# Level sums and level products of the two halves of the heads, issued alternately head by head

### What does this kernel compute?

```python
def step(state, inp):                      # RWKV-7, one token
    r_t, w_t, k_t, v_t, kk_t, a_t = inp
    sa = jnp.einsum('bhvk,bhk->bhv', state, -kk_t)
    state = (state * w_t[:, :, None, :]
             + sa[..., :, None] * (kk_t * a_t)[..., None, :]
             + v_t[..., :, None] * k_t[..., None, :])
    return state, jnp.einsum('bhvk,bhk->bhv', state, r_t)
...
for i in range(DEPTH):
    h = rms_norm(x, norm_mix_pre[i])
    z = h @ w_in[i]
    y_rwkv = rwkv7_time_mix(...)           # 8 heads of 64, the scan of step
    y_dsa = dsa_attention(...)             # 8 heads, top-256 keys
    mix = jnp.concatenate([y_rwkv, y_dsa], axis=-1).astype(x.dtype) @ w_out[i]
    x = x + rms_norm(mix, norm_mix_post[i])
    ...                                    # feed-forward and gated input embedding
```

### Which lines change?

The waits of products and sums come first; then, for each of the four heads of a half, its sums (of one half) and its products (of the other half) are issued. The increments of the semaphores stay on the last head's last matmul. The turned sums follow as before.

```diff
-            def level_products(h, s, l):
+            def await_products(h, s, l):
                 if l == 0:
 
                     need(pe, level_added[h], LV * s)
...
                     pe.wait_ge(t0_ready[h], s + 1)
                 else:
                     pe.wait_ge(level_added[h], LV * s + l)
-                for hd in range(HH):
-                    for c, (a, b) in enumerate(over):
...
-                last.then_inc(level_x[h], 1)
-
-            def level_sums(h, s, l):
+
+            def product_of(h, s, l, hd):
+                for c, (a, b) in enumerate(over):
+                    if l < LV - 1:
+                        last = pe.matmul(ps_l[h][b, 0, hd, :], mx[h][s % 2][a, c, hd, :], tt[h][s % 2][a, 0, hd, :], start=True, stop=True)
+                    else:
+
+                        last = pe.matmul(ps_l[h][later(b), 0, hd, first], mx[h][s % 2][earlier(a), c, hd, second], tt[h][s % 2][earlier(a), 0, hd, first], start=True, stop=True)
+                if hd == HH - 1:
+                    last.then_inc(level_x[h], 1)
+
+            def await_sums(h, s, l):
                 pe.wait_ge(level_x_copied[h], LV * s + l + 1)
                 need(pe, level_added[h], LV * s + l)
-                for hd in range(HH):
-                    for a, b in over:
...
-                last.then_inc(level_sum[h], 1)
+
+            def sum_of(h, s, l, hd):
+                for a, b in over:
+                    if l < LV - 1:
+                        last = pe.matmul(ps_l[h][b, 1, hd, :], xs[h][b, hd, :], tt[h][s % 2][b, 1, hd, :], start=True, stop=True)
+                    else:
+                        last = pe.matmul(ps_l[h][earlier(b), 1, hd, second], xs[h][later(b), hd, first], tt[h][s % 2][later(b), 1, hd, second], start=True, stop=True)
+                if hd == HH - 1:
+                    last.then_inc(level_sum[h], 1)
 
             def level_sums_turned(h, s, l):
                 if l == LV - 1:
...
                 levels = [(h, s, k) for h, s, k in both if 0 <= s < TILES]
                 for h, s, k in levels:
                     if k % 2:
-                        level_sums(h, s, k // 2)
-                for h, s, k in levels:
-                    if k % 2 == 0:
-                        level_products(h, s, k // 2)
+                        await_sums(h, s, k // 2)
+                    else:
+                        await_products(h, s, k // 2)
+
+                for hd in range(HH):
+                    for h, s, k in levels:
+                        if k % 2:
+                            sum_of(h, s, k // 2, hd)
+                    for h, s, k in levels:
+                        if k % 2 == 0:
+                            product_of(h, s, k // 2, hd)
                 for h, s, k in levels:
                     if k % 2:
                         level_sums_turned(h, s, k // 2)
```

### Where does the old version spend its time?

How to read it: one execution, slowest core, us unless ns; L and a number is a source line. 1 busy time by engine, 2 the same in 40 slices (tenths; PEclk the granted TensorE clock), 3 DMA queues, 4 the chain that set the end, 5 groups by cost and what they waited for, 6 DMA issues and landing times. The chain is left out here.

```text
span 854.9 us, 18331 instructions; the slowest of 8 cores (843.3 to 854.9 us)
## 1 busy us (share of the span) xinstructions
PE 739.9 (87%) x8080; PEld 544.4 (64%) x8080; DVE 479.8 (56%) x727; ACT 303.0 (35%) x482; POOL 174.3 (20%) x114
## 2 busy tenths in 40 slices
PE   2896899988950899999999999999998875998956
PEld 0255776665620379668867887768887644786844
DVE  2643439896596666666643322232233248898883
ACT  2323135342560122222223322332322227675752
POOL 1717214162091000000100000000000003254440
PEclk9558999996985899999999999999998987999977
DMA  8202811514203710012030201001054419899900
GB/s 257 65 5 94 150 30 68 162 45 127 75 25 109 262 52 3 27 30 73 2 125 2 102 2 51 2 2 51 3 167 182 171 56 321 294 330 307 346 3 25
DMA packets 40574, 89.79 MB, mean 105 GB/s; under 512 B 3952, under 2 KB 23824, under 8 KB 35248
## 3 DMA queue, kind: packets, MB, share of 16 engines
q1 hardware_dynamic: 40496, 88.63, 32.3%
HBM read 78.13 MB, written 10.49 MB: 104 GB/s over the span
## 5 line engine op out<-in xcount | busy, mean ns | idle before, releaser
L1416 DVE COPY_PREDICATED inverse_and_transpose<-shape_table_but_identity,ps_level 128x512 f32<-128x512 uint32 (+1 forms) x80 | 53.9, 673 | 111.0 <-PE ps_level L999 94.3
L1126 PE MATMUL acc_after_side_steps<-x_then_h,w_attention 128*128 128x512 f32 x128 | 72.2, 661 | 21.9 <-DMA w_attention<-w_attn 21.2
L1278 ACT ACTIVATE level_product<-ps_level 128x256 f32<-128x256 f32 (+1 forms) x80 | 29.1, 363 | 173.2 <-PE ps_level L975 124.4
L129 PE MATMUL acc<-h_hi,w_hi 128*128 128x512 f32 x160 | 69.5, 434 | 13.0 <-POOL h_lo L459 9.0
L1343 POOL TENSOR_TENSOR state<-state_before_decay,chunk_decays 128x128 f32<-128x128 f32 x32 | 13.8, 432 | 326.6 <-DVE state_before_decay L1435 326.6
L1131 PE MATMUL acc_after_side_steps<-w_attention,x_then_h 128*128 128x128 f32 x512 | 73.1, 287 | 0.0
L131 PE MATMUL acc<-h_lo,w_hi 128*128 128x512 f32 x160 | 66.1, 413 | 0.0
L130 PE MATMUL acc<-h_hi,w_lo 128*128 128x512 f32 x160 | 66.1, 413 | 0.0
L1131 PEld LDWEIGHTS acc_after_side_steps<-w_attention,x_then_h 128*128 128x128 f32 x512 | 61.7, 191 | 4.0
L1690 DVE TENSOR_TENSOR w_lo<-x_then_h,w_hi 128x2048 fp32r<-128x2048 f32 x15 | 49.2, 3310 | 7.7 <-ACT w_hi L1571 7.7
L129 PEld LDWEIGHTS acc<-h_hi,w_hi 128*128 128x128 f32 x160 | 32.0, 200 | 33.4 <-issue 14.5
(11 more groups left out here) (288 smaller groups left out, 1599.6 us busy)
## 6 DMA issues: line engine op xcount, KB each, us to landing
x_then_h<-w_units SPq DMA_DIRECT2D x24, 1024.0 KB, 7.4
w_raw<-w_in SPq DMA_DIRECT2D x19, 512.0 KB, 5.0
w_attention<-w_units SPq DMA_DIRECT2D x9, 1024.0 KB, 8.5
rwkv_factors<-bias_then_factors SPq DMA_DIRECT2D x16, 512.0 KB, 6.3
factors<-rwkv_factors SPq DMA_DIRECT2D x32, 256.0 KB, 4.0
keys<-w_units SPq DMA_DIRECT2D x8, 1024.0 KB, 8.5
w_attention<-w_attn SPq DMA_DIRECT2D x12, 512.0 KB, 5.4
x_then_h<-xT SPq DMA_DIRECT2D x16, 256.0 KB, 9.2
```

Source lines behind the costliest of these rows:

```text
L129: pe.matmul(out, a_hi, b_hi, start=first, stop=False)
L1126: last = pe.matmul(ps_side[:, 0, :], rows, kept.h[:, b, cut[x]], start=(b == 0), stop=(b == KB - 1))
L1416: dve.copy_predicated(tt[h][s % 2][:, x, :, :], region(l + 1, x), ps_l[h][:, x, :, :]).then_inc(level_added[h], 1)
```

### How long did it take before?

| | |
|---|---|
| Median of 3 runs | 855.29 us (855.15 to 859.64) |
| Profiled execution: span of its slowest core (core 1), which is its own time | 854.9 us (all cores 843.3 to 854.9) |
| TensorE (PE) busy | 739.9 us, 87% |
| VectorE (DVE) busy | 479.8 us, 56% |
| ScalarE (ACT) busy | 303.0 us, 35% |
| L987, matmuls of the sums | 1024, 224 ns each on average |
| L975, matmuls of the products | 226 ns each on average |
| L999, matmuls of the turned sums | 220 ns each on average |
| L987, from first to last | 309.8 to 672.7 us |

### What did the forecast say?

TensorE was taken to bound the kernel where the change acts. Gains of 5 us in 64 slots and 5 us in 16 slots without turned sums, taken as 8 us, gave 847.5 us, range 841 to 855.

### What happened to the run time?

Run time went up by 2.6%.

The change makes the kernel slower: 878.88 us median of 4 runs (877.39 to 881.12) against 856.78 us for the kernel before (855.15 to 859.64), a ratio of 1.026 with a 95% interval of 1.023 to 1.029. The forecast was 847.5 us. In most of the experiments some executions ran longer, at a lower granted clock on one die: ratios leave those out, medians include them.

A forecast was written before the change was run, and what follows sets the result against it.

The forecast's parts named there:

- TensorE bounds the stage, so its time in a slot comes off the span, or adds to it: Between 390 and 480 us, TensorE is busy 89.95 of 90 us, so what it saves in a slot shortens the span.
- Sums and products use different quadrants, and four quadrants together take 13 ns a load where two take 27: In a usual slot, sums on diagonal quadrants interleave with products off it: 32 loads in 0.42 us instead of 0.75.
- In the slots at the last level nothing waits, and alternating gives 0.3 us each; small tiles may give less: In 16 slots without turned sums, 0.98 us falls to about 0.65, saving 5 us in all.
- The turned sums wait for the last sum, so of 0.33 us only 0.08 is left in a usual slot: Turned sums start after 0.67 us instead of 0.75: 0.08 us gained in each of 64 slots, 5 us.
- The two waits put ahead are met early: Waits of products and sums, moved ahead of the heads, are met early, as TensorE hardly idles; no size given.
- The strongest way to slower: Turned sums start 0.2 us later, losing 0.12 us in each of 64 slots: 8 us up, 863; slower given 0.06.

### Why was the prediction wrong?

The main cause of the slowdown is that the change makes TensorE change its tile size seven times between sums and products, instead of once, in each of the 30 slots in which one half of the heads is at the last level (32x32 tiles) and the other isn't (64x64 tiles). Each added change costs 0.13 us of TensorE, which bounds this stage; 6 x 0.13 x 30 = 23 us, and the kernel was measured 22 us slower (878.88 against 856.78 us), 20 of them in this stage. Four runs show it. With the alternation kept out of those slots alone the kernel was level with the one before (ratio 0.998); with it only in those slots it had the whole loss (1.028, against 1.026 for the change); with heads taken in twos, so that 2 changes are added and not 6, it had a third (1.008); and with the last level multiplied in full 64x64 tiles, everything alternating, the loss turned into a small gain (0.994).

The prediction reasoned in five steps.

- *TensorE bounds the stage, so its time in a slot comes off the span, or adds to it.* This held: TensorE was busy for 87.33 of 88 us in the middle of the stage after the change, and a stretch of 60 slots grew from 291.3 to 311.0 us.
- *Sums and products use different quadrants, and four quadrants together take 13 ns a load where two take 27.* This held for tiles of one size. The 32 loads of a usual slot start within 0.43 us after the change, 14 ns each, where 0.42 us was forecast. With the turned sums left out, alternating takes 0.62 us for a usual slot where blocks take 0.91 us. The Trainium skill, in "TensorEngine Tiling (Array Packing)", section Tiling Modes, lists four tiles in the 64x64 mode and says that tiles operate independently. The traces agree, with 14 ns a load against 27.
- *In the slots at the last level nothing waits, and alternating gives 0.3 us each; small tiles may give less.* This is the step that failed, and it decided the sign. It treated a 32x32 part as a small quadrant that could run beside a 64x64 one. The traces show that it doesn't: the loads of the two sizes never overlap, each group's begin 0.04 to 0.08 us after the other's have ended, and the slot with sums at the last level went from 0.98 to 1.77 us instead of to 0.65. Slots with products at the last level, which the prediction counted as usual ones, went from 1.60 to 2.37 us. The same section of the Trainium skill says that changing the tiling mode, not just the tile, drains TensorE. The traces fit that, at 0.13 us for each added change; that the array is empty at a change they don't show, as the modelled ends of the matmuls reach 0.07 us past the start of the next group. The trace before held the warning too: in its slots with one size the loads of the products begin between the last loads of the sums, in those with two sizes they begin only 0.04 or 0.08 us after the last load of the sums has ended.
- *The turned sums wait for the last sum, so of 0.33 us only 0.08 is left in a usual slot.* Right in kind, and the 0.08 us were mis-sized: nothing is left. The turned sums start 0.75 us after the first sum in the traces before and after. The last sum is loaded 0.41 us after the first in both, as 16 loads in the two quadrants of the sums take 27 ns each whatever runs beside them, and from that load to the turned sums 0.34 us pass in both; the prediction had put 0.32 us behind a last load at 0.35. The matmuls of the products, which end 0.28 us earlier now, are not what comes next. So the wait was already there before, hidden behind the loads of the products; in the 2 slots without products the trace before shows it, 0.4 us in all. With alternation in the usual slots alone the kernel measured a ratio of 0.998.
- *The two waits put ahead are met early.* This held: with alternation in the usual slots alone, the 60 slots take 290.8 us against 291.3 us.

The strongest way to slower that the prediction gave, quadrants that do not run side by side in the usual slots, with 863 us, was not what happened either: with the turned sums left out, the same 60 slots took 259.5 us alternating and 268.6 us in blocks; size changes were in none of its terms.

### What carries over to other kernels?

Small matmuls of different tile positions can gain from being alternated, but only while all of them have one tile size: keep matmuls of one size together, or give a step a larger tile than it needs, when its neighbours have that size. Before sizing such a gain, find what the next instruction waits for: where it waits for one of the two groups, only the pace of that group counts, and work moved in beside it brings nothing. In the timeline of weight loads, groups that overlap and groups that end before the next begins tell the two cases apart in the kernel as it is.

### What did the runs show of the hardware?

- A change of tile size between 32x32 and 64x64 costs TensorE 0.13 us for each one added (0.79 us for 6, 0.27 us for 2), and weight loads of the one size never overlap those of the other.
- Float32 matmuls in 64x64 tiles show as two loads each, which take 27 ns each in two quadrants and 13 to 14 ns with all four in use.
- With the turned sums left out, alternating saved 0.25 us in each slot with 64x64 tiles alone (9.1 us over 36 slots in the trace), but only 4 us of the 14 expected in the medians (9 us by the median core), with a mean granted clock of the slowest core of 0.870 to 0.874 against 0.877 to 0.899 for the blocks. Whether the denser use of TensorE lowers the clock stays open.
